# ScalarE's function tables loaded by hand in a two-stack transformer kernel, with one table for exp and ln in the stick-breaking attention

## What was changed

ScalarE's tables are now loaded by instructions in the source, each behind the last use of the table in front, mostly ahead of the wait for the next function's data. In the stick-breaking attention one table that holds both exp and ln is loaded ahead of the projections, and none in the loop. Load instructions that were put in automatically are gone everywhere. The one-element Silu ahead of the expert loop, which made a table load there, is gone too. The source now asks for 23 loads on the path that runs.

```diff
             me = Engine(act, act_link, act_stage, STAGES, round_tile)
+            act.preload_act_table_set("sigmoid_and_others")
...
+            def table(name):
+
+                act.preload_act_table_set(name)
...
             act.drain().then_inc(mix_copied, 1)
+            table("sqrt_and_others")
             me.pump(me.d + CNV - 1)
...
             f(tc[:, 0, :], tc[:, 1, :], ACT.Sqrt).then_inc(root_out, 1)
+            table("silu_and_others")
             me.wait(normed)
...
             f(ah[:, 4:8, :], gb[:, :, :], ACT.Copy).then_inc(mix_hi, 1)
+            table("sqrt_and_others")
             for nb in range(2):
                 me.wide_half(KG, False)
...
             def router_and_experts(layer):
 
                 root()
+                table("exp_and_others")
...
                 f(rs[:, :, 51:52], rs[:, :, 50:51], ACT.Exp).then_inc(rexp_out, 1)
+                table("silu_and_others")
                 me.barrier()
...
-                f(sil[:, 0, 0:1], ident[:, 0:1], ACT.Silu)
...
+                table("sqrt_and_others")
                 me.barrier()
...
                 f(ah[:, 2 * b:2 * b + 2, :].rearrange("p k t -> p (k t)"), xT[:, 2 * b:2 * b + 2, :].rearrange("p k t -> p (k t)"), ACT.Copy).then_inc(turn_hi, 1)
+            table("natural_log_exp_and_others")
...
                     f(zs[:, g, :], zs[:, g, :], ACT.Exp).then_inc(share_ready, 1)
+            table("sqrt_and_others")
             act.wait_ge(sb_pv, SB_HEADS)
...
+            table("trig_and_small")
             me.wait(sin_in)
...
+            table("exp_and_others")
             me.wait(lam_in)
             f(stat[:, 40:40 + 2 * DEPTH], stat[:, 32:32 + 2 * DEPTH], ACT.Exp).then_inc(lam_out, 1)
+            table("sqrt_and_others")
             me.barrier()
 
             for layer in range(DEPTH):
...
                 f(stat[:, MSQ_OUT:MSQ_OUT + 6], stat[:, MSQ_IN:MSQ_IN + 6], ACT.Sqrt).then_inc(root_out, 1)
+                table("exp_and_others")
...
                     if step == N_MAPS:
+                        table("sqrt_and_others")
                         me.wait(root_in)
...
                 wide_and_squares()
 
                 root()
+                table("exp_and_others")
                 split_banks(KT, 4, gain=row + ROW_CROSS)
...
                         f(cpT[:, i, :], PS[:, 2 + i, :], ACT.Copy).then_inc(x_copied, 1)
+                table("sqrt_and_others")
                 me.wait(x_pv)
```

## What the kernel has to compute

```python
z = jnp.einsum("bhqd,bhkd->bhqk", qb, kb) * scale        # 16 heads of 64
causal = s_idx < t_idx
log_keep = jnp.where(causal, jax.nn.log_sigmoid(-z), 0.0)
later = lax.cumsum(log_keep, axis=3, reverse=True) - log_keep
a = jnp.where(causal, jnp.exp(jax.nn.log_sigmoid(z) + later), 0.0)
outs.append(jnp.einsum("bhqk,bhkd->bhqd", a, vb))
...
y = (xf - mu) * lax.rsqrt(var + LN_EPS)                  # layer_norm: a square root on ScalarE
y = xf * lax.rsqrt(jnp.mean(xf * xf, axis=-1) + EPS)     # rmsnorm: the same
jax.nn.silu(gate) * up                                   # in each expert
jax.nn.softmax(s, axis=-1)                               # attention maps and cross attention
```

## Baseline

| | before |
|---|---|
| time, median of 3 runs | 2394.11 us (2392.8 to 2397.28) |
| the profiled execution's own time | 2395.47 us |
| its span | 2393.8 us |
| TensorE (PE) busy | 2011.4 us, 84% of the span |
| VectorE (DVE) busy | 894.0 us, 37% |
| ScalarE (ACT) busy | 729.6 us, 30% |
| GpSimd (POOL) busy | 81.2 us, 3% |
| chain that ended last | PE 60%, DMA 20%, DVE 8%, DMA issue of SyncE 5%, ACT 4%, issue 2% |
| ACT_TABLE_LOAD, all | 32 |

### Its profile

How to read it: one execution, slowest core, us unless ns; L and a number is a source line. 1 busy time by engine, 2 the same in 40 slices (tenths; PEclk the granted TensorE clock), 3 DMA queues, 4 the chain that set the end, 5 groups by cost and what they waited for, 6 DMA issues and landing times.

```text
span 2393.8 us, 30705 instructions
## 1 busy us (share of the span) xinstructions
PE 2011.4 (84%) x11899; PEld 1474.2 (62%) x11899; DVE 894.0 (37%) x1859; ACT 729.6 (30%) x1194; POOL 81.2 (3%) x100
## 2 busy tenths in 40 slices
PE   5878988888877689888888486987999979988998
PEld 5755444444476565444444286876889868777996
DVE  3952101011064441111111355663544545644543
ACT  4321101010144411110000144543545445444553
POOL 1910000000000000000000000000000000000000
PEclk9978999999988779999999787989999989899999
DMA  7156999999961159999999552323465542233552
GB/s 260 45 214 265 422 422 422 422 422 422 416 215 62 26 240 399 422 422 422 422 422 422 230 153 93 114 89 97 149 191 180 144 139 80 89 114 111 186 173 77
DMA packets 147037, 575.34 MB, mean 240 GB/s; under 512 B 12626, under 2 KB 24860, under 8 KB 97788
## 3 DMA queue, kind: packets, MB, share of 16 engines
q1 hardware_dynamic: 144732, 566.75, 62.1%
q0 software_dynamic: 2208, 7.28, 1.1%
HBM read 572.93 MB, written 1.05 MB: 240 GB/s over the span
## 4 chain that ended last, share of the span: by engine, by line
PE 60%; DMA 20%; DVE 8%; SPq 5%; ACT 4%; issue 2%; DVEq 0%; ACTq 0%; POOL 0%; PEldq 0%; PEld 0%; POOLq 0%
PE PS L634 56%; DMA raw_more<-in_expert_w_up_dram 11%; DMA raw<-in_expert_w_up_dram 8%; SPq L502 4%; PE PS L713 2%; DVE gb L1545 2%; DVE w_lo L1427 1%; ACT L1107 1%; ACT sp L1107 1%; ACT PS L1107 1%; PE PS L1034 1%; PE PS L970 0%; ACT w_hi L1102 0%; SPq L447 0%; DMA rbias<-in_router_expert_b_dram 0%
## 5 line engine op out<-in xcount | busy, mean ns | idle before, releaser
L1427 DVE TENSOR_TENSOR w_lo<-raw,w_hi 128x1024 fp32r<-128x1024 f32 (+3 forms) x324 | 378.9, 1178 | 361.7 <-ACT w_hi L1102 359.4
L1102 ACT ACTIVATE w_hi<-raw 128x1024 fp32r<-128x1024 f32 (+3 forms) x324 | 325.5, 1015 | 336.6 <-PE PS L634 313.1
L634 PE MATMUL PS<-ah,w_hi 128*128 128x256 f32 x1216 | 351.3, 289 | 8.7 <-DVEq L403 6.4
L634 PE MATMUL PS<-al,w_hi 128*128 128x256 f32 x1216 | 348.7, 287 | 0.0
L634 PE MATMUL PS<-ah,w_lo 128*128 128x256 f32 x1216 | 348.3, 286 | 0.0
L634 PEld LDWEIGHTS PS<-ah,w_hi 128*128 128x128 f32 x1216 | 238.6, 196 | 10.1 <-issue 9.6
L634 PEld LDWEIGHTS PS<-al,w_hi 128*128 128x128 f32 x1216 | 238.5, 196 | 0.1
L634 PEld LDWEIGHTS PS<-ah,w_lo 128*128 128x128 f32 x1216 | 238.2, 196 | 0.0
L634 PE MATMUL PS<-raw_more,xe 128*32 128x512 f32 x1024 | 137.5, 643 | 51.8 <-DMA raw_more<-in_expert_w_up_dram 51.7
L634 PE MATMUL PS<-raw,xe 128*32 128x512 f32 x1024 | 134.7, 638 | 45.9 <-DMA raw<-in_expert_w_up_dram 44.2
L634 PE MATMUL PS<-w_hi,ah 128*128 128x512 f32 (+4 forms) x408 | 158.6, 389 | 14.5 <-DVEq L403 9.8
(11 more groups left out here) (323 smaller groups left out, 2530.8 us busy)
## 6 DMA issues: line engine op xcount, KB each, us to landing
raw<-in_expert_w_up_dram SPq DMA_DIRECT2D x128, 1024.0 KB, 25.9
raw_more<-in_expert_w_up_dram SPq DMA_DIRECT2D x128, 1024.0 KB, 26.2
raw<-in_expert_w_down_dram SPq DMA_DIRECT2D x64, 1024.0 KB, 23.3
raw_more<-in_expert_w_down_dram SPq DMA_DIRECT2D x64, 1024.0 KB, 22.5
raw<-in_mlp_w_dram SPq DMA_DIRECT2D x128, 512.0 KB, 4.4
raw<-in_cross_wkv_dram SPq DMA_DIRECT2D x32, 512.0 KB, 4.3
raw<-in_odd_w_qkv_dram SPq DMA_DIRECT2D x24, 512.0 KB, 7.9
raw<-in_even_w_in_dram SPq DMA_DIRECT2D x20, 512.0 KB, 9.4
```

The lines of the kernel that those rows point to most:

```text
L634: return pe.matmul(outp, lhsT, rhs, start=start, stop=stop, skip_group_check=True)
L1102: act.activation(tile_view(w_hi, d % CNV, d), tile_view(raw, slots[n], d), ACT.Copy).then_inc(hi_ready, 1)
L1427: dve.tensor_tensor(tile_view(w_lo, d % CNV, d), tile_view(raw, slots[n], d), tile_view(w_hi, d % CNV, d), ALU.subtract).then_inc(lo_ready, 1)
```

## Forecast, written ahead of the run

TensorE is busy for 84% of the span, but ScalarE-VectorE hand-overs hold it up where the change acts, table loads of 1.28 us on the chain; 8.1 plus 9.0 gives 17.1 us of 2394.1, so 2377 us, range 2372 to 2383.

## On the chip

New time over old: 0.9888, so faster.

The changed kernel takes 2369.7 us in the median of four runs (2368.1 to 2373.7), the kernel before 2395.7 us beside it. The ratio is 0.9888, with a 95% interval of 0.9859 to 0.9917: 26 us are gone, or 24.4 us between the two profiled spans. The forecast was 2377 us, 2372 to 2383.

A forecast was written before the change was run, and what follows sets the result against it.

The forecast's parts named there:

- danger to the other side: Behind the attention loop: TensorE's clock, 0.73, stays low longer, products some 24 us long take twice their time; 2401 us; slower 0.02.
- the two terms of the forecast: Stick-breaking loop, nine loads, 8.1 us; norms and cross attention, seven loads on the chain, 9.0 us; sum 17.1 us.
- 8.1 us for the loop: Stick-breaking loop: nine loads go; groups one to four give back 2.56, 2.5, 2.1 and 1.0 us.
- 9.0 us for the others: Cross attention's first softmax and the root behind, in two layers, plus three more norm or root loads: seven loads, 9.0 us.
- the last exp of a group would meet VectorE's mask: Stick-breaking loop: ScalarE's last exp of a group then meets VectorE's masks, so not all load time comes back.
- the mask's old end: Loop groups two to four: gain read from mask ends 773.01, 789.27, 806.90 against exp starts 775.52, 791.35, 807.91.
- 1.0 was forecast: Fourth group of the loop: mask ends at 806.90, exp had started at 807.91, so 1.0 us comes back.
- 2.5 was forecast: Second group of the loop: mask ends at 773.01, exp had started at 775.52, so 2.5 us comes back.
- 2.1 was: Third group of the loop: mask ends at 789.27, exp had started at 791.35, so 2.1 us comes back.
- The choice of the loads: Outside the loop: four loads in cross attention over two layers, two expert-stage norms and the second stack's first root are on the chain.
- The loads called hidden: Remaining loads of before: already hidden behind a wait for VectorE, TensorE or a transfer, and give nothing.
- The expert stages, bound by transfers: Expert stages: bound by transfers, they keep their length.

## Afterwards

### Why the prediction was wrong on the size

**The main cause.** The direction was right: the kernel is faster because sixteen table loads of 1.28 us left the chain of waits, nine in the stick-breaking loop (13.6 us with these alone changed) and seven at norms and cross attention (10.7 us with those alone moved). The size was wrong: 24 to 26 us where 17.1 us were forecast. The loads themselves gave about 17 us, 10.0 in the loop and 7.0 outside. The rest came from TensorE, which did the same products in less time because more of them ran at 2.4 GHz: 3.1 us at the router behind the loop, 0.9 us in the loop, and 1.7 and 1.6 us in the two layers of cross attention; 1.0 us was lost again between loop and router. That is 23.3 of the 24.3 us that the two halves measured. The step that failed is the assumption under the whole sum that every other duration stays what it was, TensorE's among them; the clock had been thought of only as a danger to the other side. That TensorE's low clock costs time in this kernel is shown: with its gaps in the loop filled with 100 useless products, while all nine loads stayed, the kernel went from 2383.9 to 2371.6 us, 12.4 us faster. That the two terms of the forecast add up to the 17 us that the loads gave is luck: 8.1 us for the loop were too few, 9.0 us for the others too many.

**The loop.** The forecast took 8.1 us for nine loads, 1.28 us each less what VectorE's masks take. With useless products in TensorE's gaps, so that its clock is at 0.97 with the loads and without them, the loop takes 66.1 us with nine loads and 56.1 us with none: 10.0 us. As the kernel stands, with the loop changed alone, the loop went from 74.6 to 63.7 us, 10.9 us, and the whole kernel from 2394.6 to 2381.0 us, 13.6 us. 3.1 us of the difference are at the router, 30 us behind the loop: its products took 11.1 us at 1.2 GHz before, 8.0 us at a mean of 0.71 after, TensorE busy all the time in both.

**The router's clock.** That these 3.1 us are the clock is shown by the rows; why the clock differs there is only narrowed down. The kernel that kept its nine loads and had its gaps filled also took 8.0 us, so the loads as such are not it. In the nine profiles of this case, with loads, without and with fillers, the clock always rose 2.7 to 6.0 us behind the first product after the loop, stayed at 2.4 GHz for 23.9 us, and fell close to the moment at which TensorE, idle for 4.8 us at the norm, came back for the router. In the three profiles with the slow router TensorE came back 0.75 to 1.4 us behind the fall; in the six with the fast one, between 0.3 us ahead of it and 0.6 us behind. The router of the first expert stage agrees: TensorE came back 1.0 us or more behind the fall in all nine, and all nine ran it at 1.2 GHz throughout. These are the last 0.7 us ahead of TensorE's return, in the kernel before, where the clock has fallen, and in the changed one, where it has not:

```profile
853.59:854.29 0.70, 0.00 (x0) 0.00 (x0) 0.70 (x3) 0.00 (x0) 0.00 (x0) 0.50 1.01 421
```

```profile
841.61:842.31 0.70, 0.00 (x1) 0.01 (x1) 0.70 (x3) 0.70 (x1) 0.00 (x0) 1.00 1.06 445
```

So less than a microsecond in the time of return goes with 3.1 us at the router. No run moved that moment alone, and each kernel has one profile (the changed one two): that the change brings the fast router in every execution is not shown.

**The masks.** That the last exp of a group would meet VectorE's mask was right: it now waits 2.22, 1.57 and 0.55 us in the second, third and fourth group. The gain of each group was read from the mask's old end, and that was not fixed. In the fourth group the mask ended 6.09 us behind the start of the abs before (800.81 to 806.90), and 5.03 us behind it after (790.37 to 795.40), and 2.0 us came back where 1.0 was forecast. Ahead of that mask stand TensorE's sums over later keys; here is VectorE waiting for the first of them, the kernel before first and the changed one second:

```profile
802.21 0.55 DVE L1805 TENSOR_TENSOR zs<-zs,PS 128x384 f32<-128x384 f32 x1 [1.44 <-PE PS L634]
```

```profile
790.85 0.56 DVE L1824 TENSOR_TENSOR zs<-zs,PS 128x384 f32<-128x384 f32 x1 [0.51 <-PE PS L634]
```

In the other two groups it went the other way, 1.7 us where 2.5 was forecast in the second and 1.0 us where 2.1 was in the third; in the third a stretch at 1.2 GHz fell on the first of the sums in the profile after. With TensorE at 2.4 GHz in these groups the mask lets the exp start 5.1 us behind the abs in all three, and the loop's loads give the 10.0 us.

**The seven loads outside the loop.** Forecast 9.0 us; with them moved alone the kernel went from 2394.6 to 2383.9 us, 10.7 us. The choice of the loads was right. Directly they gave 7.0 us, 0.9 to 1.2 us each: with the load gone the next wait, for VectorE or for TensorE's scores, ended last a little later. Against that, the products of cross attention behind the load took 1.7 us less in one layer and 1.6 us in the other, at a granted clock of 1.00 in place of 0.92. That is 10.3 us in all. That the clock causes this second part was not tested there with fillers; it rests on the rows of busy time and clock. It is also less sure than the first: all six such stretches with the loads in the old places hold some time at 1.2 GHz, and four of twelve with the loads moved still do, one in each of the two profiles of the changed kernel.

**What held.** That the source of a load does not matter: with all loads by hand in the old places the kernel took 2394.6 us against 2395.5. The loads called hidden were not priced one by one, but the sites on the chain account for the gain without them. The expert stages, bound by transfers at about 420 GB/s, kept their length and handed on what was gained ahead of them. The danger named in the forecast, a low-clock stretch in the 96 products behind the loop, came only to a small part: from the first of them to the router they took 29.5 us before and 30.6 us after, against 3.2 us gained at the router.

**The price of a switch.** The Trainium skill, "ScalarE: Activation LUTs", section "What ACT_TABLE_LOAD costs", has about 1283 ns for a load and a drain of about 1380 ns with every switch, 2.66 us in all. The first figure agrees with the 1.28 us of every load here. The second is not seen: in the loop with loads and fillers an activation ended, a load ran from 751.78 to 753.06, and the next activation began at 753.07. By that section nine switches would be worth 24 us, an estimate; the two kernels at one clock, 0.97, give 10.0 us in the loop, and the measurement decides.

```profile
751.78 1.28 ACT L1119 ACT_TABLE_LOAD   x1
753.07 1.48 ACT L1115 ACTIVATE sp<-sp 128x1536 f32<-128x1536 f32 x1
```

The Trainium skill, "TensorE: Matmul & The Clock Gate", section "HAM oscillation — how this bites in real kernels", tells of a kernel whose TensorE falls to the low clock behind repeated waits for DMA. The granted clock in the loop's rows agrees, 0.70 to 0.74 with the loads in place and 0.75 to 0.79 without; here the waits are for ScalarE and VectorE.

### What to carry to other kernels

Price a wait that is taken out of TensorE's chain by its own length and then ask which products behind it run at 1.2 GHz, also those a stage later: here 24 us came back where the loads themselves gave 17. When the clock may be part of a gain, compare two kernels at the same granted clock, for instance by giving idle TensorE harmless products in both; these products alone were worth 6.4 to 12.4 us here. Load a function table behind the last use of the one in front and ahead of the wait, and look for one table that holds all functions of a loop.

### What was not expected of the hardware

- Extra work made the kernel faster: 46 and 100 more 128x128x128 float32 products in gaps of the loop took it from 2383.9 to 2377.6 and to 2371.6 us.
- The clock of a stretch that is busy from end to end can differ between kernels that have the same work there and 29 to 31 us of nearly dense products ahead of it. The router's products ran at 0.50 in the three profiles with the loads and no fillers in the loop, and at 0.71 or 0.72 in the six without loads or with fillers. What parts the two sets in the rows is less than a microsecond between the fall of the clock at the norm and TensorE's return.
- An automatic load is not always behind its activation's wait. In the kernel before, the load for the root behind the stick-breaking attention ran at 834.36 us and had ended 17 us ahead of its activation at 852.80; the one for the first softmax of cross attention ran only when the maximum had come (1640.99 us). That one stands behind a barrier of the stage, and the load took the wait on itself.
